# Fetching the first weights of five projections one stage earlier, in a two-layer decoder step

**Profile.** How to read it: one execution, slowest core, us unless ns; L and a number is a source line. 1 busy time by engine, 2 the same in 40 slices (tenths; PEclk the granted TensorE clock), 3 DMA queues, 4 the chain that set the end, 5 groups by cost and what they waited for, 6 DMA issues and landing times. The chain is left out here.

```text
span 6057.4 us, 67758 instructions
## 1 busy us (share of the span) xinstructions
PE 5276.6 (87%) x23974; PEld 4144.6 (68%) x23974; DVE 2893.2 (48%) x6596; ACT 1368.6 (23%) x2154; POOL 379.6 (6%) x406
## 2 busy tenths in 40 slices
PE   7698578679999999999876975777899999999997
PEld 4467435558788888888744764446587888888886
DVE  0477441112677884444305774411126778744443
ACT  1021020212233333222210210201122334322222
POOL 6110020000000000000061100100000000000000
PEclk9898669879999999999988986788899999999998
DMA  3220111323444456555331201112234435565553
GB/s 110 60 59 1 31 35 42 111 77 104 152 141 136 177 187 226 194 194 193 130 94 55 59 1 33 33 63 91 82 128 143 136 131 194 200 213 194 191 192 123
DMA packets 351215, 713.78 MB, mean 118 GB/s; under 512 B 57977, under 2 KB 172490, under 8 KB 348298
## 3 DMA queue, kind: packets, MB, share of 16 engines
q1 hardware_dynamic: 332618, 605.92, 30.4%
q10 hardware_dynamic: 2304, 67.11, 2.6%
q0 software_dynamic: 16064, 37.82, 2.1%
HBM read 565.51 MB, written 145.20 MB: 117 GB/s over the span
## 5 line engine op out<-in xcount | busy, mean ns | idle before, releaser
L2651 PE MATMUL ps<-hh,uh 128*128 128x512 f32 x2048 | 827.6, 404 | 0.0
L2651 PE MATMUL ps<-hh,ul 128*128 128x512 f32 x2048 | 802.8, 392 | 0.0
L2651 PE MATMUL ps<-hl,uh 128*128 128x512 f32 x2048 | 801.2, 391 | 0.0
L2533 DVE TENSOR_TENSOR vl<-vraw,vh 128x1024 fp32r<-128x1024 f32 x256 | 313.6, 1225 | 757.1 <-ACT vh L2631 757.1
L2736 PE MATMUL ps<-vh,zh 128*128 128x512 f32 x2048 | 632.6, 390 | 7.1 <-DVE zl L2536 7.1
L2736 PE MATMUL ps<-vl,zh 128*128 128x512 f32 x2048 | 631.8, 390 | 0.0
L2736 PE MATMUL ps<-vh,zl 128*128 128x512 f32 x2048 | 631.8, 390 | 0.0
L2631 ACT CAST vh<-vraw 128x1024 fp32r<-128x1024 f32 x256 | 270.0, 1055 | 958.4 <-PE ps L2736 943.1
L2361 DVE TENSOR_TENSOR ul<-raw,uh 128x1024 fp32r<-128x1024 f32 x256 | 313.0, 1223 | 357.2 <-PE ps L2651 354.3
L2736 PEld LDWEIGHTS ps<-vh,zh 128*128 128x128 f32 x2048 | 385.6, 188 | 87.9 <-issue 7.9
L2651 PEld LDWEIGHTS ps<-hh,ul 128*128 128x128 f32 x2048 | 386.6, 189 | 83.7
(11 more groups left out here) (534 smaller groups left out, 6668.8 us busy)
## 6 DMA issues: line engine op xcount, KB each, us to landing
raw<-peer_ut SPq DMA_DIRECT2D x256, 512.0 KB, 3.7
vraw<-peer_v SPq DMA_DIRECT2D x256, 512.0 KB, 3.4
acts<-ht SPq DMA_DIRECT2D x256, 256.0 KB, 2.2
gates<-gates_out ACTq DMA_DIRECT2D x16, 4096.0 KB, 13.5
gt<-gates SPq DMA_DIRECT2D x64, 1024.0 KB, 7.8
acts<-acts SPq DMA_DIRECT2D x256, 256.0 KB, 3.5
wb<-w_in SPq DMA_DIRECT2D x8, 2048.0 KB, 8.0
wb<-peer_wq SPq DMA_DIRECT2D x8, 2048.0 KB, 8.0
```

What stands on the lines that cost most here:

```text
L2533: nc.vector.tensor_tensor(vlow[:, w, :], vraw[:, w % 2, :], value(vhigh[:, w, :]), ALU.subtract).then_inc(v_low, 1)
L2651: last = nc.tensor.matmul(g.ps[:, A_BANK + slot % 2, :], u, h2[y][:, k, :], start=(k == 0 and m == 0), stop=(k == KD - 1 and m == 2))
```

**Timings so far.**

| what | value |
|---|---|
| time, median of 3 runs (lowest to highest) | 6059.29 us (6055.61 to 6067.27) |
| the profiled execution: its own time, its span | 6059.5 us, 6057.4 us |
| mean granted TensorE clock over the span | 0.915 |
| PE (matmul) busy | 5276.6 us, 87% |
| PEld (weight load) busy | 4144.6 us, 68% |
| DVE (VectorE) busy | 2893.2 us, 48% |
| ACT (ScalarE) busy | 1368.6 us, 23% |
| POOL (GpSimd) busy | 379.6 us, 6% |
| fetch of 2048 KB of `wb` (`w_in`, `peer_wq`), issue to landing, median | 8.0 us |
| fetch of 1024 KB, `w_dn_up` and `w_att_up` | 6.9 and 6.1 us |

**Computes.**

```
for l in range(DEPTH):                       # DEPTH = 2, D_MODEL = 1024
    cols = split_columns(rms_norm(h, norm_mix[l]) @ w_in[l])
    o_dn  = ...                              # gated delta rule, 512 wide
    o_att = ...                              # sparse attention, 512 wide
    y = sigmoid(g_dn) * (o_dn @ w_dn_up) + sigmoid(g_att) * (o_att @ w_att_up)
    h = h + y @ w_o
    h = h + mem_attend(h, mk, mv, norm_mem_q[l], w_mq[l], w_mo[l])
    q = rms_norm(h, norm_ffn[l]) @ wq        # then the 128 x 128 experts
    h = h + experts(q, ...)
```

**Change tried.**

- `linear` can be told that a chunk's fetch has been issued elsewhere (`loaded`, a semaphore for each of the first two chunks) and where its chunks lie (`place`). The projections pass both through to it.
- The first two chunks of the `nat` and `pq` projections are now issued in the stage of the norm ahead of them. So the norm's scratch leaves `wb`: its squares go into the norm's own destination, and its rows into a buffer that the caller gives (`o_all` in the mixer, `raw` in the expert block).
- The two chunks of `w_dn_up` are issued during a stage of the sample's attention, into the second half of `wb`. The chunks of `w_att_up` are issued during the first up projection, into the first half. Chunk 0 of `w_o` is issued during the second up projection, into the second half; chunk 1 of `w_o` is still issued when its own stage begins.
- The new semaphores are cleared after the projections that use them. The two norms of the memory block keep `wb` for their scratch, and its projections fetch as before.

```diff
@@ -161,16 +161,16 @@
-def norm_transposed(g, src, tiles, gains, dst, extra=None):
+def norm_transposed(g, src, tiles, gains, dst, rows, extra=None):
     nc = g.nc
     with ExitStack() as ctx:
         gain = ctx.enter_context(g.buffer("gain", [P, 1, KD], FP32))
         ss = ctx.enter_context(g.buffer("ss", [P, 4, tiles], FP32))
-        idle = g.wb[:].rearrange("p a k n -> p (a k n)")
-        xn = idle[:, 0:2 * D].rearrange("p (u n) -> p u n", u=2)
-        sq = idle[:, 2 * D:(2 + tiles) * D].rearrange("p (t n) -> p t n", t=tiles)
+        xn = rows[:, 0:2 * D].rearrange("p (u n) -> p u n", u=2)
+        sq = dst.rearrange("p k n -> p (k n)")[:, 0:tiles * D].rearrange("p (t n) -> p t n", t=tiles)
         with stage(g, "gain_in", "squared", "rooted", "vec", "scaled", "turned", "placed") as (
                 block, gain_in, squared, rooted, vec, scaled, turned, placed):
             @block.sync
...
@@ -257,15 +258,18 @@
     n_v, n_a = sum(to_vector), body - sum(to_vector)
     with stage(g, name + "_w0", name + "_w1", "v_full", "a_full", "v_free", "a_free", "aside") as (
             block, w0, w1, v_full, a_full, v_free, a_free, aside):
-        w_in = (w0, w1)
+        w_in = tuple(there or here for here, there in zip((w0, w1), loaded))
         def wbuf(u):
+            if place:
+                return place(u)
             return g.wb[:, u].rearrange("p k n -> p (k n)")[:, 0:nk * nw].rearrange("p (k n) -> p k n", k=nk)
         @block.sync
         def _(sp):
             for u in range(2):
-                sp.dma_start(wbuf(u), weights(u)).then_inc(w_in[u], 16)
+                if not loaded[u]:
+                    sp.dma_start(wbuf(u), weights(u)).then_inc(w_in[u], 16)
             if ahead:
                 ahead(sp, "sync")
             if chunks > 2:
...
@@ -336,6 +340,11 @@
                 drain(act, False, a_full, a_free, n_a, 2, "scalar")
+def small_weights(g, n):
+    return g.wb[:].rearrange("p a k n -> p (a k n)")[:, n * 2048:(n + 1) * 2048].rearrange("p (k n) -> p k n", k=H)
 def copy(g, kind, dst, src):
     if kind == "vector":
         return g.nc.vector.tensor_copy(dst, src)
...
@@ -1833,6 +1842,12 @@
             sc = sbi("sc", B * AH, TOPK_S)
             pT = sbi("pT_s", P, HALVES, B * AH)
             with stage(g, "turned", "back", "multiplied") as (block, turned, back, multiplied):
+                @block.sync
+                def _(sp):
+                    up = weight_rows(d["w_dn_up"], l, 0, H, 0, 512)
+                    for u in range(2):
+                        sp.dma_start(small_weights(g, 2 + u), up(u)).then_inc(up_in[u], 16)
                 @block.tensor
                 def _(pe):
                     def dots(n):
...
@@ -1890,21 +1905,42 @@
-def merge(g, l, d, ot, oat, gate):
+def merge(g, l, d, ot, oat, gate, up_in):
     nc = g.nc
-    for w, src, first in ((d["w_dn_up"], ot, 0), (d["w_att_up"], oat, KD)):
-        def scale(kind, m, out):
-            v = halves(gate[:, ds(m + first, 1), :])
-            return nc.vector.tensor_tensor(v, v, out, ALU.mult)
-        channel_major(g, "up", weight_rows(w, l, 0, H, 0, 512), src, H, 512, 2, scale, only="vector")
-    with stage(g, "added") as (block, added):
-        @block.vector
-        def _(dve):
-            nc.vector.memset(g.ht[:, :, TOK:TOKP], 0.0)
-            nc.vector.tensor_tensor(g.ht[:, :, 0:TOK], gate[:, 0:KD, :], gate[:, KD:2 * KD, :], ALU.add)
-    token_major(g, "w_o", weight_rows(d["w_o"], l, 0, KD, 0, 512), g.ht, KD, 512, 2,
-                lambda kind, t, j, ps: add_to_x(g, t, j, ps), only="vector")
+    up, att = (weight_rows(d[n], l, 0, H, 0, 512) for n in ("w_dn_up", "w_att_up"))
+    w_o = weight_rows(d["w_o"], l, 0, KD, 0, 512)
+    with ExitStack() as ctx:
+        att_in = [ctx.enter_context(nc.semaphore(g.unique(f"att_w_in{u}"))) for u in range(2)]
+        wo_in = ctx.enter_context(nc.semaphore(g.unique("wo_w_in0")))
+        def scale(first):
+            def evac(kind, m, out):
+                v = halves(gate[:, ds(m + first, 1), :])
+                return nc.vector.tensor_tensor(v, v, out, ALU.mult)
+            return evac
+        def att_ahead(eng, kind):
+            if kind == "sync":
+                for u in range(2):
+                    eng.dma_start(small_weights(g, u), att(u)).then_inc(att_in[u], 16)
+        def wo_ahead(eng, kind):
+            if kind == "sync":
+                eng.dma_start(g.wb[:, 1], w_o(0)).then_inc(wo_in, 16)
+        channel_major(g, "up", up, ot, H, 512, 2, scale(0), only="vector", ahead=att_ahead,
+                      place=lambda u: small_weights(g, 2 + u), loaded=up_in)
+        channel_major(g, "up", att, oat, H, 512, 2, scale(KD), only="vector", ahead=wo_ahead,
+                      place=lambda u: small_weights(g, u), loaded=att_in)
+        with stage(g, "added") as (block, added):
+            @block.vector
+            def _(dve):
+                nc.vector.memset(g.ht[:, :, TOK:TOKP], 0.0)
+                nc.vector.tensor_tensor(g.ht[:, :, 0:TOK], gate[:, 0:KD, :], gate[:, KD:2 * KD, :], ALU.add)
+        token_major(g, "w_o", w_o, g.ht, KD, 512, 2, lambda kind, t, j, ps: add_to_x(g, t, j, ps), only="vector",
+                    place=lambda u: g.wb[:, 1 - u], loaded=(wo_in, None))
+        for x in (*att_in, wo_in):
+            nc.sync.sem_clear(x)
 def add_to_x(g, t, j, ps, w=512):
...
@@ -2222,10 +2260,18 @@
     nc = g.nc
     with peer_buffers(g) as f, ExitStack() as ctx:
         g.wb = f.wb
-        norm_transposed(g, g.x, NT, d["norm_ffn"].rearrange("l (k p) -> p l k", p=P)[:, ds(l, 1), :], g.ht)
         raw, h2, qT, keysT = f.raw, f.h2, f.qT, f.keysT
-        sems = [ctx.enter_context(nc.semaphore(g.unique(n))) for n in ("keys_in", "u_in0", "u_in1", "u_in2", "u_in3", "split")]
-        keys_in, u_in, split = sems[0], sems[1:5], sems[5]
+        sems = [ctx.enter_context(nc.semaphore(g.unique(n))) for n in (
+            "keys_in", "u_in0", "u_in1", "u_in2", "u_in3", "split", "pq_w0", "pq_w1")]
+        keys_in, u_in, split, pq_in = sems[0], sems[1:5], sems[5], sems[6:]
+        pq = weight_rows(d["peer_wq"], l, 0, KD, 0, 512)
+        def first(eng, kind):
+            if kind == "sync":
+                for u in range(2):
+                    eng.dma_start(g.wb[:, u], pq(u)).then_inc(pq_in[u], 16)
+        norm_transposed(g, g.x, NT, d["norm_ffn"].rearrange("l (k p) -> p l k", p=P)[:, ds(l, 1), :], g.ht[:],
+                        raw[:].rearrange("p u k n -> p (u k n)"), extra=first)
         uview = d["peer_ut"].rearrange("i p n -> p i n")
         def load_u(sp, n):
...
@@ -2250,7 +2296,7 @@
         def evac(kind, m, out):
             return copy(g, kind, halves(qT[:, ds(m, 1), :]), out)
-        channel_major(g, "pq", weight_rows(d["peer_wq"], l, 0, KD, 0, 512), g.ht, KD, 512, 4, evac, ahead=ahead)
+        channel_major(g, "pq", pq, g.ht, KD, 512, 4, evac, ahead=ahead, loaded=pq_in)
         peer_experts(g, l, d, f, keys_in, u_in, load_u)
         for s in sems:
             nc.sync.sem_clear(s)
...
@@ -2898,8 +2944,10 @@
             ptf = early.enter_context(g.buffer("key_pagef", [P, P], FP32))
             el = early.enter_context(g.buffer("key_lane", [P, 1], FP32))
             kT = early.enter_context(g.buffer("keysT_s", [P, KGRP, B, 4, PAGE], FP32))
-            sems = [early.enter_context(nc.semaphore(g.unique(n))) for n in ("tables_in", "table_in", "rows_ready")]
-            work = key_rows(g, l, d, choice, rows, sems)
+            sems = [early.enter_context(nc.semaphore(g.unique(n))) for n in (
+                "tables_in", "table_in", "rows_ready", "nat_w0", "nat_w1")]
+            work = key_rows(g, l, d, choice, rows, sems[:3])
+            nat_weights = weight_rows(d["w_in"], l, 0, KD, C_Z, wn)
             def first(eng, kind):
                 if kind == "gpsimd":
...
@@ -2907,12 +2955,17 @@
                     gather_keys(g, d, eng, rows, kT, 0, 14)
                 else:
                     work(eng, kind, ptf[:], pti, el[:])
-            norm_transposed(g, g.x, NT, d["norm_mix"].rearrange("l (k p) -> p l k", p=P)[:, ds(l, 1), :], g.ht, extra=first)
+                if kind == "sync":
+                    for u in range(2):
+                        eng.dma_start(g.wb[:, u].rearrange("p k n -> p (k n)")[:, 0:KD * wn]
+                                      .rearrange("p (k n) -> p k n", k=KD), nat_weights(u)).then_inc(sems[3 + u], 16)
+            norm_transposed(g, g.x, NT, d["norm_mix"].rearrange("l (k p) -> p l k", p=P)[:, ds(l, 1), :], g.ht[:],
+                            o_all[:].rearrange("p t h n -> p (t h n)"), extra=first)
+            token_major(g, "nat", nat_weights, g.ht, KD, wn, 4,
+                        lambda kind, t, j, ps: copy(g, kind, g.nat[:, t, ds(j * wn, wn)], ps),
+                        pool_work=lambda pool: gather_keys(g, d, pool, rows, kT, 14, 112), loaded=sems[3:])
             for s in sems:
                 nc.sync.sem_clear(s)
```

(30 more changed lines are left out.)

**After the run.** Change in run time: -1.0%.

| | before | after |
|---|---|---|
| median (lowest to highest) | 6060.23 us (6055.61 to 6067.27), 4 runs | 6002.3 us (5984.57 to 6002.87), 4 runs |
| ratio, 95% interval | | 0.9896 (0.9876 to 0.9917) |
| the profiled execution: its own time, its span | 6059.5 us, 6057.4 us | 5984.57 us, 5982.5 us |
| mean granted TensorE clock over the span | 0.915 | 0.922 |

The kernel became about 58 us faster by the medians. The ratio, which is not the quotient of the two medians, amounts to 63 us, with an interval of 50 to 75 us. On another chip, beside two of the experiments, the same two kernels gave 0.9905 (0.9887 to 0.9923).

The account below looks back on a forecast made before the run. Serial projection stages (barrier, fetch, TensorE) bound the kernel where the change acts, except nat, ended by GpSimd's gathers. Gains of 27.6 us a layer, 55 us for two, gave 6059 - 55 = 6004 us, between 5988 and 6020 us.

Parts of the forecast that it names:

- Counting from the issue to the first matmul: Merge's up projections, w_o and pq: an earlier fetch returns only issue to first matmul, 27.6 us a layer, 55 for two.
- The estimate of about 1.5 us for the stage's own start: Up projections: about 1.5 us of idle left for the barrier, estimated from pq's 2.4 us, giving 5.8 and 5.4 us.
- Nat gave nothing: nat projection: no gain, as GpSimd's last gather ends the stage; up to 7 us a layer if the step follows TensorE.
- The clock: Start of the second up projection: shorter idle may keep the clock up, worth a few us a layer, not counted.
- The extra semaphore clears: With weights sharing DMA engines with the norm's gain and key gathers, may cost about what the clock gives; not counted.
- The contention that the prediction named as the way to a slower kernel: w_in's 3.2 MB slow gather issue by half beside nat, some 60 us a layer: 6124 us; slower given 0.02.

**Why the prediction was right.**

The forecast was 6004 us, 55 us faster; measured were 6002.3 us, some 58 us faster by the medians.

- **Main cause.** In front of the merge's two up projections, of `w_o` and of `pq`, TensorE had stood idle for a fetch that was issued only after the stage's opening barrier. With the fetches issued a stage earlier, TensorE's idle time before them fell from 7.33 to 1.44, 6.97 to 1.98, 16.17 to 8.12 and 10.65 to 2.67 us in the first layer, and these waits were on the path. Early fetches in the merge alone made the kernel 45.5 us faster (ratio 0.9925, 0.9911 to 0.9939), and for `pq` alone 17.6 us (0.9971, 0.9959 to 0.9983).
- **Counting from the issue to the first matmul, and not the whole idle time, was right.** The prediction took 5.8, 5.4, 8.2 and 8.2 us for the four projections, 27.6 us a layer. The first layer gave 5.9, 5.0, 8.1 and 8.0 us, and the mean over all profiled layers is 26.0 us. Had the whole idle time before the four been counted, 41.1 us a layer, the gain would have been put at 82 us. The estimate of about 1.5 us for the stage's own start came out at 1.4 and 2.0 us.
- **Nat gave nothing, as said.** The prediction argued that GpSimd's last gather, which ends at 165.8 us, and not TensorE's end at 162.4 us, sets the end of that stage. With `nat` alone fetched early, TensorE was through 9 us sooner and the kernel was as fast as before (ratio 0.9996, 0.9986 to 1.0006). Since the next stage begins only 8 us after the last gather, the gather's part in it needed proof. With 24 of the 98 gathers left out, the next stage began 4.5 us sooner, and the early fetch, added to that, shortened the stretch by another 9.5 and 8.1 us.
- **The clock was named but left out of the sum, and this is the term that was mis-sized.** Before, the second up projection began at half clock after 6.97 us of idle time and took 30.89 us; after, with 1.98 us of idle time ahead of it, it took 28.29 us. Views by windows of that projection (us, busy time by engine, granted clock, DMA share, GB/s), before:

```profile
938.00:970.00 32.00, 30.89 (x128) 26.06 (x128) 5.12 (x8) 0.00 (x0) 0.00 (x0) 0.91 0.09 34
```

after:

```profile
925.00:953.00 28.00, 27.92 (x128) 24.24 (x128) 4.87 (x7) 0.00 (x0) 0.00 (x0) 1.00 0.22 75
```

The granted clock is 1.00, the 2.4 GHz level, in all of the stretch after; before, part of it was at 1.2 GHz. In all six profiled layers with the early fetch this projection took 28.29 us, and in the ten without it 30.2 to 30.9 us, a difference of 2.2 us in the mean. The Trainium skill, "TensorE: Matmul & The Clock Gate", section "Loop structure matters more than you think", shows a wait of TensorE for a DMA between bursts as what lets the clock fall to half; the trace agrees for this projection. In front of `w_o`, where 8.12 us of idle time remain, less came back: it went from 71.88 us at a mean clock of 0.96 to 70.57 us at 0.98. In the means, `w_o` is 1.1 us shorter, `pq` 0.8 us and the first up projection 0.1 us, so shorter matmul stretches give 4.2 us a layer in all.
- **What adds up.** The mean merge stretch is 206.1 us over ten passes without and 184.9 us over six passes with the early fetch, and `pq` 145.8 and 137.1 us. That is 21.2 and 8.7 us a layer, 60 us for two layers. Of it, 52 us are the waits, where the prediction counted 55 us, and some 8 us are the shorter matmul stretches, for which it counted nothing. The two misses partly cancel. The medians' 58 us and the interval of 50 to 75 us cannot part 55 from 60 us, so that the forecast came within 2 us of the median is in part luck. The extra semaphore clears, also left out of the sum, show no cost of their own in this account.
- **The contention that the prediction named as the way to a slower kernel did not come.** In the kernel after, the first two chunks of `w_in` are issued at 20.7 us and the second has landed at 32.7 us, while the gathers run from 23.05 us on. They still issued every 1.25 us, and the stage after the norm began its gathers at 43.48 us, against 43.57 us before. The Trainium skill, "Perfetto Trace Analysis", section "DMA Instruction — SWDGE (GPSIMD)", says that the interval shown for such a transfer is the writing of its descriptors and not the movement of data. The trace agrees: a gather shows 0.95 us and lands 2.5 us after its issue (median). So what fills GpSimd here is the issuing, and it did not slow with the traffic.

Left open is why the step out of `nat` takes 8.36 us after the last gather, or 6.70 us after the last eviction where GpSimd is through early. The two other stages of a layer that end with such gathers are followed by the next stage 2.6 to 2.9 us after the last one, and the stages of the merge 0.8 to 1.3 us after VectorE's last work. The profile names only the barrier, and no run looked into it.

**What to carry to other kernels.**

A fetch that stands behind a stage's barrier is worth the time from its issue to the first matmul, and nothing of the idle time ahead of the issue. Before counting it, look at which engine ends the stage: beside a chain of 98 GpSimd gathers the same edit was worth nothing, and 8.1 to 9.5 us a layer once 24 of them were gone. Where a gap shrinks from 7 to 2 us, look at the granted clock too, since the first matmuls behind the gap can come back to full speed: that was worth 2.2 us in the mean for a projection of 30.5 us.

**What the runs showed of the hardware.**

The same untouched stretch of code takes different times with the clock that it is granted: the prompt's attention with its 300 matmuls ran in 105 us at a mean of 0.78 and in 120 us at 0.66 within one execution. This was the kernel with the early fetches in the merge alone. TensorE is idle for 28 to 33% of the stretch, and where the clock falls and rises in it differs from pass to pass; what decides that was not tested. Over the eight profiled executions, the prompt's attention of both layers together took 223.9 to 237.4 us. That spread of 13.5 us is a quarter of this change's gain, so two profiled executions are best compared stretch by stretch and not by their spans. That the other engines' busy time is the same in both passes shows that only TensorE is slower.
